# Expert rows added to the residual rows in DRAM by an accumulating indirect DMA, in place of stores, gathers and sums

### What is the reference?

```python
def moe(x, router_w, router_bias, w_gate, w_up, w_down):
    xt = x.reshape(-1, D_MODEL)
    ...   # top-1 of 4 groups, top-2 experts of the 4 inside it
    w_sel = w_sel / jnp.sum(w_sel, -1, keepdims=True)
    combine = jnp.einsum('nk,nke->ne', w_sel, jax.nn.one_hot(e_idx, N_EXPERTS, dtype=F32))
    y = jnp.zeros_like(xt)
    for e in range(N_EXPERTS):            # 16
        h = jax.nn.silu(xt @ w_gate[e]) * (xt @ w_up[e])     # width 512
        y = y + combine[:, e:e + 1] * (h @ w_down[e])
    return y.reshape(shp)

# in trunk, for each of the two layers, ALPHA = 4 ** 0.25
x = layer_norm(ALPHA * x + h, ln_mix_g[layer], ln_mix_b[layer])
f = moe(x, ...)
x = layer_norm(ALPHA * x + f, ln_ffn_g[layer], ln_ffn_b[layer])
```

### What does the change do?

Each pair of token and expert gets its weight, divided by ALPHA, before the expert runs, in a list beside the token's number (three columns where one was). The copies out of PSUM scale by it. The rows of `X` are also stored to a new DRAM tensor `x_sum`, and each expert's 128 output rows are added to rows of it by an indirect DMA of GpSimd that accumulates; slots without a token add to spare rows. Each addition waits until the one before it has landed. After the last, SyncE reads the five row tiles back into `X`, which now holds x + f / ALPHA, and the LayerNorm runs on it with its epsilon divided by ALPHA squared, in two scalar-tensor-tensor operations of VectorE per tile. `y_rows`, the gathers from it, the weighting by ScalarE, both sums by VectorE and the addition of the bias by GpSimd are gone.

```diff
-        slot_list = [nc.dram_tensor(f"slot_list{l}", [SLOTS, 1], I32).ap() for l in range(2)]
-        y_rows = [nc.dram_tensor(f"y_rows{l}", [SLOTS, D], F32).ap() for l in range(2)]
+        slot_list = [nc.dram_tensor(f"slot_list{l}", [SLOTS, 3], I32).ap() for l in range(2)]
+        x_sum = [nc.dram_tensor(f"x_sum{l}", [T + 5 * P, D], F32).ap() for l in range(2)]
...
+                for t in range(NT):
+                    sp.dma_start(x_sum[l][P * t:P * t + ROWS[t], :], X[0:ROWS[t], t, :]).then_inc(xsum_out, 16)
...
+            def rows_back(l):
+                for u in range(2):
+                    sp.wait_ge(y_stored[u], arrivals(l, 8))
+                for t in range(NT):
+                    sp.dma_start(X[0:ROWS[t], t, :], x_sum[l][P * t:P * t + ROWS[t], :]).then_inc(x_back[t], 16)
...
-                        last = mm(bank[3][:, 0:NE], holds[:, n, :], tok_of[:, k, NE * t:NE * t + NE],
+                        last = mm(bank[3][:, 0:3 * NE], holds[:, n, :], tok_of[:, k, t, :],
...
-                def weighted(t):
-                    act.wait_ge(ysel_in[t], 32 * (q // 2 + 1))
-                    copy(Y1[t][0:ROWS[t], :], Y1[t][0:ROWS[t], :], wsel[0:ROWS[t], 0, t:t + 1])\
-                        .then_inc(ysel_scaled, 1)
...
-                    copy(YO[u][:, 0:512], bank[7][:, :]).then_inc(y0_out, 1)
-
-                def store(u, g, e):
-                    act.wait_ge(y0_out, g + 1)
-                    act.wait_ge(y1_out, g + 1)
-                    act.dma_start(y_view(l)[0, :, bass.ds(e, 1), :].rearrange("s o d -> s (o d)"), YO[u])\
-                       .then_inc(y_stored[u], 16)
-
-                def step(i, v, before, more=True):
+                    act.wait_ge(w_ready, g + 1)
+                    copy(YO[u][:, 0:512], bank[7][:, :], w_cur[:, u:u + 1]).then_inc(y0_out, 1)
...
-                        dve.wait_ge(ysel_scaled, l * NT + t + 1)
-                        y1, y2 = Y1[t][0:r, :], Y2[t][0:r, :]
-                        mine(V.scalar_tensor_tensor(y1, y2, wsel[0:r, 1, t:t + 1], y1, ALU.mult, ALU.add))
-                        mine.settle()
-                        last = V.scalar_tensor_tensor(x, x, ALPHA, y1, ALU.mult, ALU.add)
-                    last.then_inc(norm_sum, 1)
-                    dve.wait_ge(norm_sum, n + 1)
+                        dve.wait_ge(x_back[t], 16 * (l + 1))
                     for half in range(2):
                         mine(V.bn_stats(w[:, 6 * half:6 * half + 6], x[:, 512 * half:512 * half + 512]))
                     mine.settle()
                     mine(V.bn_aggr(w[:, 12:14], w[:, 0:12]))
                     mine.settle()
-                    V.tensor_scalar(w[:, 13:14], w[:, 13:14], LN_EPS, None, ALU.add).then_inc(norm_stats, 1)
+                    V.tensor_scalar(w[:, 13:14], w[:, 13:14], LN_EPS / ALPHA ** 2 if q % 2 else LN_EPS, None, ALU.add).then_inc(norm_stats, 1)
...
+                def centred(t):
+                    r = ROWS[t]
+                    x = X[0:r, t, :]
+                    mine(V.scalar_tensor_tensor(x, x, lnw[0:r, t, 12:13], LNP[0:r, 1, 0, :], ALU.subtract, ALU.mult))
+
+                def shifted(t):
+                    r = ROWS[t]
+                    x, w = X[0:r, t, :], lnw[0:r, t, :]
+                    dve.wait_ge(norm_root, q * NT + t + 1)
+                    mine(V.reciprocal(w[:, 14:15], w[:, 14:15]))
+                    mine.settle()
+                    V.scalar_tensor_tensor(x, x, w[:, 14:15], LNP[0:r, 1, 1, :], ALU.mult, ALU.add).then_inc(norm_done, 1)
...
-                dve.wait_ge(xrows_out, 16 * NT * (l + 1))
                 stats(0)
+                centred(0)
                 for t in range(NT):
                     if t + 1 < NT:
                         stats(t + 1)
-                    coefficients(t)
-                    if t:
-                        finish(t - 1)
-                finish(NT - 1)
+                    shifted(t)
+                    if t + 1 < NT:
+                        centred(t + 1)
...
-                    mine(V.tensor_tensor(wsel[:, k, :], wsel[:, k, :], wsel[:, 3, :], ALU.mult))
+                    mine(V.scalar_tensor_tensor(wsel[:, k, :], wsel[:, k, :], 1.0 / ALPHA, wsel[:, 3, :], ALU.mult, ALU.mult))
+                mine.settle()
 
                 tokens = tok_f[:, :].unsqueeze(2).broadcast_to([P, NT, NE])
                 numbers = iota16[:, :].unsqueeze(1).broadcast_to([P, NT, NE])
                 for k in range(2):
                     mine(V.tensor_tensor(per(8 + k, NE), numbers, oh[:, k, :, :], ALU.mult))
-                    mine(V.tensor_tensor(tok_of[:, k, :].rearrange("p (t e) -> p t e", t=NT), tokens, oh[:, k, :, :],
-                                         ALU.mult))
+                    mine(V.tensor_tensor(tok_of[:, k, :, 0:NE], tokens, oh[:, k, :, :], ALU.mult))
+                    mine(V.tensor_tensor(tok_of[:, k, :, NE:2 * NE], wsel[:, k, :].unsqueeze(2).broadcast_to([P, NT, NE]),
+                                         oh[:, k, :, :], ALU.mult))
+                    mine(V.tensor_copy(tok_of[:, k, :, 2 * NE:3 * NE], oh[:, k, :, :]))
                 mine.settle()
                 for k in range(2):
                     mine(V.tensor_reduce(expert_of[:, k, :], per(8 + k, NE), AX.X, ALU.add))
@@ -2018,7 +2007,11 @@
                 V.scalar_tensor_tensor(pos_i[:, :, :], rank_of, float(NE), expert_of, ALU.mult, ALU.add)\
                     .then_inc(pos_ready, 1)
                 dve.wait_ge(idx_ps, l + 1)
-                V.tensor_copy(idx_all[:, 0, :], bank[3][:, 0:NE]).then_inc(idx_ready, 1)
+                V.tensor_copy(idx_all[:, 0, :, 0], bank[3][:, 0:NE]).then_inc(idx_ready, 1)
+                mine(V.tensor_scalar(no_token, bank[3][:, 2 * NE:3 * NE], 1.0, spare_row[:, 0:1], ALU.subtract, ALU.mult))
+                mine(V.tensor_copy(w_all[:, 0, :, 2], bank[3][:, NE:2 * NE]))
+                mine.settle()
+                V.tensor_tensor(idx_all[:, 0, :, 1], bank[3][:, 0:NE], no_token, ALU.subtract).then_inc(idx_ready, 1)
...
-                    V.tensor_copy(YO[u][:, 512:1024], bank[6][:, :]).then_inc(y1_out, 1)
+                    dve.wait_ge(w_ready, g + 1)
+                    V.tensor_scalar(YO[u][:, 512:1024], bank[6][:, :], w_cur[:, u:u + 1], None, ALU.mult).then_inc(y1_out, 1)
...
-            def select_and_bias(l):
-
-                def select(rows):
-                    for t in range(NT):
-                        for k, to in enumerate((Y1, Y2)):
-                            pool.indirect_dma_start(
-                                out=to[t][0:ROWS[t], :], out_offset=None, in_=rows,
-                                in_offset=bass.IndirectOffsetOnAxis(ap=pos_i[0:ROWS[t], k, t:t + 1], axis=0),
-                            ).then_inc(ysel_in[t], 16)
-
-                for u in range(2):
-                    pool.wait_ge(y_stored[u], arrivals(l, 8))
-                with pool.If(most_tokens() > P):
-                    overflow(l)
-                    select(y_rows[l])
-                with pool.Else():
-                    select(y_rows[l][0:P * NE, :])
-                pool.wait_ge(lnp_in[1], 32 * (l + 1))
-                for t in range(NT - 1):
-                    pool.wait_ge(gained, l * (NT - 1) + t + 1)
-                    G.tensor_tensor(X[:, t, :], X[:, t, :], LNP[:, 1, 1, :], ALU.add).then_inc(norm_done, 1)
-
             def experts(l):
                 base = NE * l
 
                 def gather(u, g, e):
                     at_least(pool, xg_ps, g - 1)
-                    G.tensor_copy(idx_cur[:, u:u + 1], idx_all[:, 0, bass.ds(e, 1)])
+                    G.tensor_copy(idx_cur[:, u:u + 1], idx_all[:, 0, bass.ds(e, 1), 0])
                     pool.drain()
                     pool.indirect_dma_start(
                         out=XG[u], out_offset=None, in_=x_rows[l],
                         in_offset=bass.IndirectOffsetOnAxis(ap=idx_cur[:, u:u + 1], axis=0)).then_inc(xg_in[u], 16)
 
+                def weights(u, g, e):
+
+                    at_least(pool, y0_out, g - 1)
+                    at_least(pool, y1_out, g - 1)
+                    G.tensor_copy(w_cur[:, u:u + 1], w_all[:, 0, bass.ds(e, 1), 2]).then_inc(w_ready, 1)
+
+                def add_to_rows(pairs, u, g, e):
+
+                    at_least(pool, y_stored[1 - u], arrivals(l, pairs - 1 + u))
+                    pool.wait_ge(y0_out, g + 1)
+                    pool.wait_ge(y1_out, g + 1)
+                    G.tensor_copy(row_cur[:, u:u + 1], idx_all[:, 0, bass.ds(e, 1), 1])
+                    pool.drain()
+                    pool.indirect_dma_start(
+                        out=x_sum[l], out_offset=bass.IndirectOffsetOnAxis(ap=row_cur[:, u:u + 1], axis=0),
+                        in_=YO[u], in_offset=None, compute_op=ALU.add).then_inc(y_stored[u], 16)
+
                 pool.wait_ge(state_out, 16 * 8)
                 pool.wait_ge(xrows_out, 16 * NT * (l + 1))
-                pool.wait_ge(idx_ready, l + 1)
```

(138 more changed lines are left out.)

14 lines of the change are left out of this document (2 added, 12 removed).

### What does the profiler show before the change?

How to read it: one execution, slowest core, us unless ns; L and a number is a source line. 1 busy time by engine, 2 the same in 40 slices (tenths; PEclk the granted TensorE clock), 3 DMA queues, 4 the chain that set the end, 5 groups by cost and what they waited for, 6 DMA issues and landing times.

```text
span 1501.9 us, 18000 instructions
## 1 busy us (share of the span) xinstructions
PE 1258.5 (84%) x6469; PEld 1011.3 (67%) x6469; DVE 998.2 (66%) x1458; ACT 716.0 (48%) x963; POOL 227.5 (15%) x272
## 2 busy tenths in 40 slices
PE   4999978889998599999994279987995899999940
PEld 4989877775445478888883179943454788888830
DVE  2766354442245599999993932738445999999938
ACT  2533222221012388888872342264122888888822
POOL 3101242211100110000002300136001101000023
PEclk9999989996698699999997589998986999999985
DMA  6120060010525489999963702020444899999733
GB/s 191 57 85 29 1 208 1 1 33 17 172 94 196 158 320 421 410 414 414 408 271 128 226 29 85 1 112 3 175 160 162 318 415 417 414 410 415 288 134 104
DMA packets 63069, 296.59 MB, mean 197 GB/s; under 512 B 6608, under 2 KB 32937, under 8 KB 50720
## 3 DMA queue, kind: packets, MB, share of 16 engines
q1 hardware_dynamic: 51104, 252.77, 43.6%
q0 software_dynamic: 7296, 26.22, 4.9%
q10 hardware_dynamic: 4608, 16.78, 2.8%
HBM read 268.86 MB, written 26.89 MB: 197 GB/s over the span
## 4 chain that ended last, share of the span: by engine, by line
PE 78%; DVE 13%; issue 3%; ACT 3%; POOL 2%; DMA 2%; POOLq 0%; DVEq 0%; ACTq 0%
PE bank L1026 23%; PE bank L1056 12%; PE bank L950 6%; PE bank L612 4%; PE bank L613 4%; PE bank L640 4%; PE bank L641 3%; PE bank L937 3%; PE bank L1016 2%; PE bank L1149 2%; PE bank L961 1%; DVE X L1881 1%; PE bank L599 1%; PE bank L1044 1%; PE bank L836 1%
## 5 line engine op out<-in xcount | busy, mean ns | idle before, releaser
L1174 ACT ACTIVATE GU_HIGH<-work 128x1024 fp32r<-128x1024 f32 x256 | 270.1, 1060 | 64.6 <-PE bank L1026 64.6
L1026 PE MATMUL bank<-GU_HIGH,XGT_HIGH 128*128 128x512 f32 x512 | 205.4, 401 | 13.3 <-DVE XGT_LOW_B L2029 13.3
L2053 DVE TENSOR_TENSOR WUP_LOW<-work,GU_HIGH 128x1024 fp32r<-128x1024 f32 x128 | 153.7, 1222 | 15.2 <-ACT GU_HIGH L1174 10.6
L2053 DVE TENSOR_TENSOR WGT_LOW<-work,GU_HIGH 128x1024 fp32r<-128x1024 f32 x128 | 155.6, 1223 | 12.0 <-ACT GU_HIGH L1174 3.7
L2060 DVE TENSOR_TENSOR WDN_LOW<-work,WDN_HIGH 128x1024 fp32r<-128x1024 f32 x128 | 152.0, 1222 | 8.0 <-ACT WDN_HIGH L1174 3.6
L1174 ACT ACTIVATE WDN_HIGH<-work 128x1024 fp32r<-128x1024 f32 x128 | 135.3, 1062 | 44.1 <-PE bank L1056 44.1
L1174 ACT ACTIVATE work<-bank 128x512 f32<-128x512 f32 (+4 forms) x148 | 59.5, 445 | 132.0 <-PE bank L694 29.6
L1026 PEld LDWEIGHTS bank<-GU_HIGH,XGT_HIGH 128*128 128x128 f32 x512 | 98.4, 192 | 34.1 <-DVE XGT_LOW_B L2029 14.5
L1174 ACT ACTIVATE W_HIGH<-work 128x1024 fp32r<-128x1024 f32 x36 | 38.0, 1057 | 150.7 <-PE bank L613 80.7
L1056 PE MATMUL bank<-WDN_HIGH,HT_HIGH 128*128 128x512 f32 x256 | 103.8, 405 | 2.8 <-DVE HT_LOW L2040 2.8
L1026 PE MATMUL bank<-WGT_LOW,XGT_HIGH 128*128 128x512 f32 x256 | 102.5, 400 | 0.0
(11 more groups left out here) (446 smaller groups left out, 2943.1 us busy)
## 6 DMA issues: line engine op xcount, KB each, us to landing
work<-in_moe_w_gate_dram SPq DMA_DIRECT2D x32, 2048.0 KB
work<-in_moe_w_up_dram SPq DMA_DIRECT2D x32, 2048.0 KB, 10.2
work<-in_moe_w_down_dram SPq DMA_DIRECT2D x32, 2048.0 KB, 9.5
y_rows<-work ACTq DMA_DIRECT2D x32, 512.0 KB
work<-in_ab_w_in_dram SPq DMA_DIRECT2D x10, 1024.0 KB, 5.3
work<-in_c_w_in_dram SPq DMA_DIRECT2D x8, 1024.0 KB, 9.1
x_rows<-X SPq DMA_DIRECT2D x8, 512.0 KB, 2.6
work<-in_c_w_out_dram SPq DMA_DIRECT2D x1, 4096.0 KB, 13.0
```

What stands on the lines that cost most here:

```text
L1026: last = mm(psum, x, w, start=(k == m == 0), stop=(k == KD - 1 and m == 2))
L1174: return nc.scalar.activation(out, in_, ACT.Copy, scale=scale)
L2053: V.tensor_tensor(low[u][:, 2 * n:2 * n + 2, :], w[u][:, 2 * n:2 * n + 2, :], high, ALU.subtract)\
```

### How long did it take before?

| | |
|---|---|
| time, median of 3 (lowest, highest) | 1504.48 us (1503.5, 1506.8) |
| the profiled execution: time, span of the core | 1503.68 us, 1501.9 us |
| mean granted TensorE clock | 0.895 |
| TensorE matmul busy | 1258.5 us (84%) |
| VectorE busy | 998.2 us (66%) |
| ScalarE busy | 716.0 us (48%) |
| GpSimd busy | 227.5 us (15%) |
| moved by DMA | 296.59 MB, mean 197 GB/s |
| SyncE's DMA queue, ScalarE's, GpSimd's: share of 16 engines | 43.6%, 2.8%, 4.9% |

### What did the forecast say?

It took TensorE to pace the expert loop and the stretch behind each layer's last expert to set the end. Saving 32 us, less 3 for the router and 3 for slower additions, gave 26 us: 1478 us, range 1468 to 1493.

### Did it help?

The kernel now needs 2.6% more time.

| | before | after |
|---|---|---|
| time, median (lowest, highest) | 1504.57 us (1503.5, 1506.8) | 1543.77 us (1539.72, 1547.13) |
| ratio, 95% interval | | 1.0257 [1.0239, 1.0274] |
| span of the profiled execution | 1501.9 us | 1544.0 us |
| TensorE matmul busy | 1258.5 us | 1287.0 us |
| GpSimd busy | 227.5 us | 273.8 us |

The changed kernel is slower by 39 us (1543.77 less 1504.57).

A forecast was written before the change was run, and what follows sets the result against it.

The forecast's parts named there:

- TensorE sets the loop's pace and keeps its work: Expert loop: TensorE is busy throughout at full clock, about 17.7 us an expert, and the change leaves its loop work alone.
- should still land before the next one has to start: Expert loop: one accumulating store per expert lands within the expert's 17.7 us; a 512 KB gather took 9.8 us.
- The route given for a slower kernel: Expert loop: chained additions over 17.7 us on full DMA engines, 19.5 us an expert, 1530 us; slower given 0.09.
- 3 us for all this: Whole kernel: slower additions cost some 3 us in all, set against the 32 us saved.
- The stretch behind the last expert: After each layer's last expert: VectorE's five tiles fall from 38.0 to 22 us, saving 16 us a layer, 32 in all.
- Called a draw: Last store to VectorE's start: 12.5 us before, 12 us after with last addition and first tile read back.
- The router: Router, each layer: four more VectorE operations and wider list matmuls cost about 1.5 us a layer.

### Why the forecast of 1478 us was wrong

**The main cause of the slowdown is a drain of GpSimd's queue ahead of every indirect DMA, which lasts until GpSimd's previous indirect DMA has landed.** The change gives GpSimd a second indirect DMA for each expert. With the drains, gather and addition land one after the other: one addition landed 12.3 us after its start and the drain behind it ended 0.2 us later, the next gather took 10.2 us and its drain ended 0.1 us later. 52 of the 64 indirect DMAs of the two expert loops started 0.7 to 0.9 us after the one before had landed. On average a gather took 8.8 us and an addition 8.7 us until landed; with the 0.8 us ahead of each that is 19.1 us, more than the 17.75 us in which TensorE does an expert, so TensorE waits for gathered rows (64.5 us in all, 16.1 us before the change). It pays twice: of the 76 us that the two loops grew by, 51 us are time in which it is idle and 25 us are the same matmuls at a lower mean clock (0.92 to 0.93 in place of 0.96 to 0.97). Without the drains and the index copies that need them the kernel took 1478.9 us in place of 1543.8; with the drains alone put back it took 1537.7 us.

**TensorE sets the loop's pace and keeps its work: right of the kernel before, wrong of the one after.** Its work stayed the same, 2688 matmuls in the two loops, but its pace was set by GpSimd's chain: the loops took 76 us longer, 38.8 us in layer 0 and 37.6 us in layer 1. (The DMA share that the forecast gives for a 35 us window of the kernel before, 1.00, is the column of the clock; the share is 1.01, which changes nothing.)

**That one addition per expert "should still land before the next one has to start": the step that failed.** The addition was costed against the addition before it, where it does fit (8.5 us median until landed, with 17.75 us to do it). It was not costed against the gather in the same engine's order, with a drain between them. The sign was in the trace of before: at the head of the first loop a drain behind a gather took 5.53 us and ended at 505.1, as that gather landed (505.0), and one behind another gather took 2.87 us and ended as it landed, at 510.2 (510.0); the head of the second loop has the like (5.25 and 2.78 us), and the loops themselves have 0.33 us, as nothing was under way there. And the ten gathers behind the last expert, which have no drain between them, followed each other every 1.25 us. The drain in the new function stood in the diff.

**The route given for a slower kernel, full DMA engines and additions over 17.7 us each, to 1530 us: right in direction, wrong in its main mechanism.** The longest addition landed after 13.8 us; without the drains the longest took 16.5 us, and one of 32 was held up by the one before (7.7 us). And the DMA share fell to 0.87 in a window where TensorE starved. Its smaller half was real: without drains, the additions cost 14.7 us (1478.9 against 1464.2 with rows overwritten in place of added). About 5 us of that lie behind the last experts (6.1 us until landed against 3.3 in layer 0, 6.1 against 3.7 in layer 1), and 7.5 us in the loops (625.4 us against 617.9), where the DMA engines are full (share 1.02 from 600 to 750 us) and the down matrices land 14.4 us after their issue instead of 9.6, so that ScalarE waits 31.7 us for some of them. The forecast had allowed 3 us for all this.

**The stretch behind the last expert: right, and a little undersized.** Forecast were 16 us a layer; it became 19.2 us and 18.2 us shorter. Five row tiles take VectorE 21.1 us in layer 0 (859.8 to 881.0), the forecast said 22. Called a draw, the way from the last copy to VectorE's first work on a row tile fell from 12.6 to 11.2 us in layer 1.

**The router: right in size.** 1.5 us a layer were forecast; up to the start of the first gather 2.3 us more went by in layer 0, and 0.8 us more in layer 1.

That the kernel without drains came out at 1478.9 us, the forecast to a microsecond, is in part luck. In its profiled execution 38 us were won behind the experts (forecast 32), 12 us were lost in the loops (forecast 3), and 0.6 us ahead of them (forecast 3): errors of 6, 9 and 2 us that cancel.

Can the addition be moved to another engine's queue, to get out of the chain? The Trainium skill, "DMA: Bandwidth & Descriptors", section "SWDGE vs HWDGE vs iDMA", states that accumulation during a DMA is to be had only from GpSimd's software-generated DMAs. In the traces every addition is issued by GpSimd, and no run here tries another engine. Nor need it be moved: with the indices read in place and no drain, gather and addition overlapped on GpSimd's queue.

### What carries over to other kernels?

Before a second DMA is given to an engine, list what stands between its DMAs in program order: a drain that was free with one DMA per step becomes a wait for the whole landing once there are two, and the sum of the landings is then to be held against the loop's period. Let indirect DMAs read their indices in place, so that no drain is needed; preparing the indices where no DMA is under way may do the same, but was not tried here. Look for the drain's price at the head of a loop, where DMAs already follow each other closely. And where the DMA engines are already full, cost an accumulating DMA by more than its plain twin, in the loop too and not only at its end.

### What did the runs show of the hardware?

- A drain of GpSimd's queue lasts until the indirect DMA that GpSimd issued before it has landed (pairs of 12.3 and 12.3 us, 10.2 and 9.9 us), and as a rule 0.33 us when none is under way. Without it, indirect DMAs of GpSimd were started 1.25 us apart (gathers of the kernel before, behind its last expert).
- An accumulating scatter of 512 KB of fp32 rows into DRAM, with little else under way, landed in 5.8 to 6.1 us, the overwriting one in 3.3 to 3.7 us; GpSimd was busy with the issue for 1.6 us in place of 1.1 us in the runs with drains.
- The profile does not count the read of the addition's target. With rows added and with rows overwritten it has the same 296.75 MB moved, 264.15 MB read and 31.77 MB written, where 32 reads of 512 KB would be 16.8 MB. Yet the additions take DMA time: without drains the down matrices landed in 14.4 us with rows added and in 9.6 us with rows overwritten, and the DMA engines moved 399 GB/s in place of 414 at shares of 1.02 and 1.00 (600 to 750 us).
- After a wait of 2.7 us in the loop TensorE's granted clock was at the level of 1.2 GHz from 1437 to 1439 us, and 24 matmuls took 7.1 us in place of 5.5 us.
